# An S5 mixer stage reordered: one of four scans placed behind the first gate inputs, and its kernel products merged

## The diff under test

The inner sums (`kernels5`) become one matmul per state tile and part instead of four on 32-column strips. `m5` gets another layout and place: ten ScalarE copies instead of six and three fills, with the zeros written by GpSimd once the sums are done. The transposed inputs use two PSUM banks that the inputs of the later scans use too, so these two `drive` calls go behind the sums. A copy of one plane of `e5` moves from ScalarE to VectorE. Scans 0 to 2 run first; the low parts of the gate's weights and of the first three quarters of the gelu follow, and then scan 3. TensorE runs three quarters of `glu` before the last `carried`, both output products wait for both halves of their input, and the numbers of zero matmuls change.

```diff
--- before.py
+++ after.py
@@ -203,7 +203,7 @@
         rows = carve(18816, 5, P)
 
         lp = carve(0, 4, 2, 512)
-        m5 = [t.rearrange("p (o i n) -> p o i n", o=2, i=ST) for t in (carve(17792, 1024), y[:, 1, :])]
+        m5 = carve(9216, ST, P)
         zf = carve(11264, 4, SEQ)
         z2f = carve(12288, 4, SEQ)
         btmp = [carve(13312 + n * 1024, ST, CL * 16) for n in range(3)] + [
@@ -216,7 +216,6 @@
         u5 = y[:, 0, :].rearrange("p (i c) -> p i c", i=ST)
         mag4 = gpost[:, :].rearrange("p (i c) -> p i c", i=ST)
         bps = accf[:, 1536:2048].rearrange("p (r c i) -> p r i c", r=2, c=CH)
-        turned5 = (accf[:, 512:1024], wk[:, 3, :])
         w5u = [carve(4096 + r * 1024, ST, CL * 16) for r in range(2)]
         ush = carve(6144, 4, CL, NC)
         pw5 = sb("pw5", [P, 2, 5, 16])
@@ -535,6 +534,10 @@
             pool.wait_ge(S("lo_a"), 1)
             low_part(pool, G.tensor_tensor, Ring().at(1), "a", 2048)
             upto(1)
+            pool.wait_ge(S("kk_psum"), 1)
+            for k in range(3):
+                G.memset(m5[32 * k:32 * k + 32, :, 0:32 * (3 - k)], 0.0).then_inc(S("m5_zero"), 1)
+                pool.wait_ge(S("m5_zero"), k + 1)
             while ring.n <= 4:
                 ring.next()
             pool.wait_ge(S("lo_b"), 5)
@@ -766,7 +769,7 @@
                 if g >= 2:
                     pe.wait_ge(S("bt_ready"), g - 1)
                 for a in range(4):
-                    last = nc.tensor.transpose(turned5[r][:, a * P:(a + 1) * P], w5[:, r, 4 * q + a, :], ident)
+                    last = nc.tensor.transpose(wk[:, 2 + g % 2, a * P:(a + 1) * P], w5[:, r, 4 * q + a, :], ident)
                 last.then_inc(S("bt_psum"), 1)
 
             def drive(q):
@@ -783,10 +786,8 @@
                     if i % 2 == 0:
                         keep_busy(spare5, 1)
                     for r in range(2):
-                        for d in range(CL):
-                            ds = slice(32 * d, 32 * d + 32)
-                            mm(accf[ds, 1536 + i * 32:1568 + i * 32], w5[:, r, i, ds], ct5[:, r, i, :],
-                               start=(i == 0 and r == 0), stop=False, skip_group_check=True)
+                        mm(accf[:, 1536 + i * 32:1568 + i * 32], w5[:, r, i, :], ct5[:, r, i, :], start=(i == 0 and r == 0),
+                           stop=False, skip_group_check=True)
 
             def skip_added():
 
@@ -799,7 +800,7 @@
                 for o in range(CL):
                     for j in range(4):
                         i = 4 * q + j
-                        mm(accf[32 * j:32 * j + 32, Y5[q] + o * NC:Y5[q] + (o + 1) * NC], m5[o // 2][:, o % 2, i, :],
+                        mm(accf[32 * j:32 * j + 32, Y5[q] + o * NC:Y5[q] + (o + 1) * NC], m5[:, i, 32 * o:32 * o + 32],
                            u5[:, i, :], start=(q != 1 and o == 0), stop=False, skip_group_check=True)
 
             def carried(q):
@@ -853,52 +854,51 @@
             pe.wait_ge(S("ct_ready"), 1)
             turned_pair(0)
             kernels5(0)
-            keep_busy(spare5, 1)
+            keep_busy(spare5, 3)
             turned_pair(1)
             pe.wait_ge(S("u_ready"), 1)
             drive(0)
             keep_busy(spare5, 1)
             to_steps(1)
+            kernels5(1)
+            turned_pair(2)
             pe.wait_ge(S("bt_ready"), 4)
-            turned_pair(2)
             drive(1)
             keep_busy(spare5, 1)
-            kernels5(1)
             turned_pair(3)
             kernels5(2)
-            pe.wait_ge(S("u_ready"), 2)
-            pe.wait_ge(S("bt_ready"), 6)
-            keep_busy(spare5, 1)
-            drive(2)
             kernels5(3)
             skip_added()
-            keep_busy(spare5, 1)
+            pe.wait_ge(S("u_ready"), 2)
             pe.wait_ge(S("bt_ready"), 8)
-            drive(3)
-            keep_busy(spare5, 6)
+            for q in range(2, 4):
+                keep_busy(spare5, 1)
+                drive(q)
+            keep_busy(spare5, 10)
             pe.wait_ge(S("m5_ready"), 1)
+            pe.wait_ge(S("m5_zero"), 3)
             for q in range(4):
                 within(q)
                 keep_busy(spare5, 1)
             pe.wait_ge(S("q5_ready"), 1)
-            for q in range(4):
+            for q, n in enumerate((0, 1, 4)):
+                keep_busy(spare5, n)
                 carried(q)
-                keep_busy(spare5, 1)
-            keep_busy(spare5, 2)
-            glu_slot, _, glu_piece = ring.next()
+            keep_busy(spare5, 6)
+            glu_slot = arrived()
             for b in range(2):
                 mm(wk[:, b, :], zero_bf[:, 0:P], zero_bf[:, :], start=True, stop=False, skip_group_check=True)
-            pe.wait_ge(S("lo_a"), glu_piece + 1)
-            glu(glu_slot, 0)
-            glu(glu_slot, 1)
-            pe.wait_ge(S("lo_b"), glu_piece + 1)
-            glu(glu_slot, 2)
+            for k in range(3):
+                glu(glu_slot, k)
+            keep_busy(spare5, 4)
+            carried(3)
+            keep_busy(spare5, 5)
             last = glu(glu_slot, 3)
             used(last)
-            keep_busy(spare5, 12)
+            keep_busy(spare5, 17)
+            pe.wait_ge(S("z2_lo"), 2)
             for p in range(2):
                 s = arrived()
-                pe.wait_ge(S("z2_lo"), p + 1)
                 used(down(s, lambda kk: (XH[:, 4 + 2 * p + kk, :], XL[:, 4 + 2 * p + kk, :]), p == 1, first=p == 0))
 
             def mlp(layer):
@@ -1568,7 +1568,7 @@
                 for g in range(first, end):
                     q, r = g // 2, g % 2
                     act.wait_ge(S("bt_psum"), g + 1)
-                    A(wt5[:, 4 * q:4 * q + 4, r, :], turned5[r].rearrange("p (a n) -> p a n", a=4), ACT.Copy)\
+                    A(wt5[:, 4 * q:4 * q + 4, r, :], wk[:, 2 + r, :].rearrange("p (a n) -> p a n", a=4), ACT.Copy)\
                         .then_inc(S("bt_ready"), 1)
 
             act.wait_ge(S("ct_psum"), 1)
@@ -1597,8 +1597,6 @@
             A(e5[:, :, 0, :], e5[:, :, 2, :], ACT.Sin, scale=float(-2 * np.pi), bias=sm5[:, 12, 0:1]).then_inc(S("e5_ready"), 1)
             inputs_out(0, 2)
             to_steps(1)
-            act.wait_ge(S("e5_ready"), 1)
-            A(e5[:, :, 2, :], e5[:, :, 0, :], ACT.Copy).then_inc(S("e5_ready"), 1)
             inputs_out(2, 4)
 
             def outputs_padded(r):
@@ -1617,16 +1615,15 @@
             inputs_out(6, 8)
             act.wait_ge(S("q5_ready"), 1)
             load_gpre(1)
-            hi_to(3)
-            for o in range(3):
-                n = 32 * (CL - 1 - o)
-                A(m5[o // 2][0:n, o % 2, :, :], zero_bf[0:n, :].rearrange("p (i n) -> p i n", n=32), ACT.Copy)
+            hi_to(2)
             act.wait_ge(S("kk_psum"), 1)
             kk = accf[:, 1536:2048].rearrange("p (i n) -> p i n", n=32)
-            for o, d, n in ((3, 0, 128), (2, 0, 32), (2, 32, 32), (2, 64, 32), (1, 0, 64), (0, 0, 32)):
-                to = 32 * (CL - 1 - o) + d
-                last = A(m5[o // 2][to:to + n, o % 2, :, :], kk[d:d + n], ACT.Copy)
+            for k in range(CL):
+                s = CL - 1 - k
+                for o in range(s, CL):
+                    last = A(m5[32 * k:32 * k + 32, :, 32 * o:32 * o + 32], kk[32 * (o - s):32 * (o - s) + 32], ACT.Copy)
             last.then_inc(S("m5_ready"), 1)
+            hi_to(3)
             for first, end in ((0, 2), (2, 3), (3, 4)):
                 act.wait_ge(S("x5_used"), end)
                 act.wait_ge(S("x5_ready"), end)
@@ -1634,7 +1631,8 @@
                 steps.link(A(zf[:, qs, :], accf[:, at:at + (end - first) * SEQ].rearrange("p (q n) -> p q n", n=SEQ),
                              ACT.Gelu_apprx_tanh))
                 A(XH[:, qs, :], zf[:, qs, :], ACT.Copy).then_inc(S("z_hi"), 1)
-            hi_to(4)
+                if end == 3:
+                    hi_to(4)
             load_gpost(0)
 
             act.wait_ge(S("glu_psum"), 1)
@@ -2209,7 +2207,8 @@
                 TT(grid(qa), by_power(pw5[:, 0, 1:5, :]), every_power(cc5[:, r, :, :]), ALU.mult)
                 link(TT(grid(qb), by_power(pw5[:, 1, 1:5, :]), every_power(cc5[:, 1 - r, :, :]), ALU.mult))
                 TT(qa, qa, qb, ALU.add if r == 0 else ALU.subtract).then_inc(S("q5_half"), 1)
-            dve.wait_ge(S("e5_ready"), 2)
+            dve.wait_ge(S("e5_ready"), 1)
+            link(V.tensor_copy(e5[:, :, 2, :], e5[:, :, 0, :]))
             dve.wait_ge(S("mag4_ready"), 1)
 
             def planes(t):
@@ -2239,17 +2238,17 @@
                 dve.wait_ge(S("z_hi"), max(end - 1, 1))
                 TT(XL[:, bs, :], zf[:, bs, :], XH[:, bs, :].bitcast(F32), ALU.subtract).then_inc(S("z_lo"), 1)
 
-            for q in range(4):
+            for q in range(3):
                 scanned(q)
             dve.wait_ge(S("lo_a"), 2)
             dve.wait_ge(S("lo_b"), 2)
-            glu_slot, out_slot = ring.next(), ring.next()
-            lo_half(glu_slot, "a")
```

(6 more changed lines are left out.)

## What the kernel has to compute

```python
def s5_mixer(h, w_in, lam_re, lam_im, log_dt, b_re, b_im, c_re, c_im, d_skip, w_glu, w_out):
    u = (h @ w_in).reshape(bsz, seq, SSM_GROUPS, SSM_CH)          # 32 groups of 16 channels
    ...                                                           # abar, bbar from lam, dt, b
    bu_re = jnp.einsum('bsgc,gpc->bsgp', u, bbar_re)              # 64 complex states a group
    bu_im = jnp.einsum('bsgc,gpc->bsgp', u, bbar_im)
    ...
    _, _, xs_re, xs_im = lax.associative_scan(combine, (a_re, a_im, bu_re, bu_im), axis=1)
    y = (jnp.einsum('bsgp,gcp->bsgc', xs_re, c_re)
         - jnp.einsum('bsgp,gcp->bsgc', xs_im, c_im)
         + d_skip[None, None] * u)
    z = jax.nn.gelu(y.reshape(bsz, seq, SSM_WIDTH))
    z = z * jax.nn.sigmoid(z @ w_glu)
    return z @ w_out
```

## The kernel as it stood

| | |
|---|---|
| time, median of 3 | 1297.75 us (1296.74 to 1298.73) |
| profiled execution: its time, its span | 1296.74 us, 1294.9 us |
| TensorE matmuls (PE) busy | 1243.5 us (96%) |
| VectorE (DVE) busy | 946.5 us (73%) |
| ScalarE (ACT) busy | 669.5 us (52%) |
| GpSimd (POOL) busy | 422.2 us (33%) |
| mean granted TensorE clock, as a share of full speed | 0.992 |

### Its profile

How to read it: one execution, slowest core, us unless ns; L and a number is a source line. 1 busy time by engine, 2 the same in 40 slices (tenths; PEclk the granted TensorE clock), 3 DMA queues, 4 the chain that set the end, 5 groups by cost and what they waited for, 6 DMA issues and landing times.

```text
span 1294.9 us, 21608 instructions
## 1 busy us (share of the span) xinstructions
PE 1243.5 (96%) x8102; PEld 1063.0 (82%) x8133; DVE 946.5 (73%) x1438; ACT 669.5 (52%) x1104; POOL 422.2 (33%) x214
## 2 busy tenths in 40 slices
PE   6989999999989999999999999999999999999998
PEld 5767888877667788887878888798999967999997
DVE  7977677767964765566696655479998975799997
ACT  5855444445463544444545544365566643455553
POOL 3024544433212455553344322000000013354543
PEclk9999999999989999999999999999999999999999
DMA  8055656536114566653647532355555424466663
GB/s 234 19 180 184 195 175 201 187 107 195 66 66 130 184 196 190 186 188 99 197 145 233 158 98 69 95 151 156 150 157 166 138 73 131 128 185 184 188 193 114
DMA packets 166368, 197.12 MB, mean 152 GB/s; under 512 B 9981, under 2 KB 131325, under 8 KB 166269
## 3 DMA queue, kind: packets, MB, share of 16 engines
q1 hardware_dynamic: 164939, 191.48, 48.3%
q10 hardware_dynamic: 1362, 4.74, 1.1%
HBM read 195.14 MB, written 1.05 MB: 152 GB/s over the span
## 4 chain that ended last, share of the span: by engine, by line
PE 78%; DVE 14%; ACT 3%; DMA 3%; issue 2%; POOL 1%; SPq 0%; DVEq 0%; ACTq 0%
PE acc L698 23%; PE wk L650 9%; PE wk L612 8%; PE wk L613 8%; PE wk L614 8%; PE wk L652 5%; PE wk L1213 1%; PE acc L612 1%; PE acc L946 1%; PE acc L1239 1%; PE acc L614 1%; PE acc L613 1%; DVE LO L470 1%; PE wk L677 1%; DVE X L2058 1%
## 5 line engine op out<-in xcount | busy, mean ns | idle before, releaser
L470 POOL TENSOR_TENSOR LO<-raw,HI 128x1024 fp32r<-128x1024 f32 (+1 forms) x158 | 393.2, 2496 | 584.2 <-ACT HI L1458 496.0
L1458 ACT ACTIVATE HI<-raw 128x1024 fp32r<-128x1024 f32 (+3 forms) x382 | 365.3, 995 | 131.0 <-PE acc L698 38.9
L470 DVE TENSOR_TENSOR LO<-raw,HI 128x1024 fp32r<-128x1024 f32 (+1 forms) x156 | 222.4, 1429 | 88.1 <-ACT HI L1458 87.8
L612 PE MATMUL wk<-X,HI 128*128 128x256 f32 x784 | 225.2, 287 | 3.0 <-ACT arena L1906 1.7
L613 PE MATMUL wk<-X,HI 128*128 128x256 f32 x784 | 222.3, 284 | 0.0
L614 PE MATMUL wk<-X,LO 128*128 128x256 f32 x784 | 222.2, 283 | 0.0
L650 PE MATMUL wk<-X,HI 128*128 128x512 f32 x512 | 182.3, 399 | 2.3 <-DVE X L2058 2.3
L612 PEld LDWEIGHTS wk<-X,HI 128*128 128x128 f32 x784 | 150.8, 192 | 6.2 <-issue 3.3
L613 PEld LDWEIGHTS wk<-X,HI 128*128 128x128 f32 x784 | 150.9, 193 | 1.0
L614 PEld LDWEIGHTS wk<-X,LO 128*128 128x128 f32 x784 | 150.8, 192 | 0.0
L652 PE MATMUL wk<-X,LO 128*128 128x256 f32 x512 | 143.5, 280 | 0.0
(11 more groups left out here) (402 smaller groups left out, 2120.7 us busy)
## 6 DMA issues: line engine op xcount, KB each, us to landing
raw<-in_mlp_w SPq DMA_DIRECT2D x128, 512.0 KB, 3.9
raw<-in_w_in SPq DMA_DIRECT2D x100, 512.0 KB, 4.6
raw<-in_w_up SPq DMA_DIRECT2D x44, 512.0 KB, 4.0
raw<-in_w_down SPq DMA_DIRECT2D x44, 256.0 KB, 3.2
raw<-in_att_w_in SPq DMA_DIRECT2D x16, 512.0 KB, 4.3
raw<-in_w_ssd_proj SPq DMA_DIRECT2D x16, 512.0 KB, 3.8
raw<-in_att_w_out SPq DMA_DIRECT2D x8, 512.0 KB, 3.8
raw<-in_w_out SPq DMA_DIRECT2D x8, 512.0 KB, 4.2
```

Source lines behind the costliest of these rows:

```text
L470: tensor_tensor(LO[:, s, cs], raw[:, s % 2, "ab".index(part), 0:m], HI[:, s, cs].bitcast(F32), ALU.subtract).then_inc(S(f"lo_{part}"), 1)
L612: mm(o, lh, rh, start=start, stop=False, skip_group_check=skip)
L1458: A(HI[:, s, j * m:(j + 1) * m], raw[:, s % 2, j, 0:m], ACT.Copy).then_inc(S(f"hi_{part}"), 1)
```

## Timing with the edit

Change in run time: +0.55%.

| | before | after |
|---|---|---|
| median of 7 runs | 1297.8 us (1296.3 to 1299.65) | 1303.11 us (1300.06 to 1310.62) |
| ratio, 95% interval | | 1.0055 [1.0033, 1.0078] |
| profiled execution: its time, its span | 1296.74 us, 1294.9 us | 1303.93 us, 1302.1 us |
| mean granted TensorE clock there | 0.992 | 0.993 |
| TensorE matmuls busy | 1243.5 us | 1251.2 us |

The changed kernel is slower by 0.55%, about 7.1 us. The ratio is that of the means (1305.03 us over 39 runs of the changed kernel, 1297.92 over seven of before); the two medians of seven differ by less, 5.3 us. The profiled spans differ by 7.2 us, and so do the times at which ScalarE starts on the gate (83.09 - 75.89). From the gate to the first matmul of the MLP it is 27.17 us (83.09 to 110.26) against 26.88 (75.89 to 102.77). So practically the whole loss lies ahead of the gate.

What follows compares the result with a forecast made beforehand. It took scan 3, hanging on the chain through m5, to bound the changed stage; sums, copies, products, carried quarters, gelu and scan put the gate 3.6 to 4.6 us later than 75.89, giving 1301.6 us, range 1297.6 to 1304.2.

Steps and rivals of the forecast that it cites:

- VectorE's scans set the end of the stage before: Stage ahead of the gate, before the change: four gapless VectorE scans, the last ending at 66.50, gate 9.4 us later.
- The inner sums end at 54.8: Inner sums on TensorE: ready at 56.7 before; moving one drive of 1.89 us behind them makes that about 54.8.
- its strongest rival: Merged sums finish by 49, scan 3 starts by 65, gate 2 us early, about 1295 us; chance of faster 0.12.
- Ten copies take 6.0 us: ScalarE's copies to m5: four take 2.38 us, so ten take 6.0, and m5 is ready near 60.8.
- Scan 3 starts when the gelu of quarter 2 is split, and the gate follows 4 us after the scan: VectorE, then the gate: gelu and splits end near 71.1, scan 3 at 76.5, gate at 80.5, or 79.5 with faster sums.
- What follows shifts with the gate: After the gate: output products and next load start from it and shift with it, 3.6 to 4.6 us later, nothing absorbing it.

## Afterwards

### Why the prediction had the direction and missed the size

The prediction was slower by 3.9 us, 1301.6 us, with a range up to 1304.2. Measured, by the ratio of 1.0055, it was slower by about 7.1 us, or 1304.9.

**The main cause.** Two things add. The path through the chunk matrix (the inner sums on TensorE, ScalarE's copies of them to m5, the products within chunks, which TensorE makes with m5) became 4.05 us longer: these products begin at 64.41 instead of 60.36. And scan 3, which was hidden behind TensorE's own queue, was put on that path. That made the stretch from these products to the gate (ScalarE's first instruction on it) 18.68 us instead of 15.53. In three other kernels with the new order this stretch was 18.58 to 18.80 us, and 15.65 with the old order put back into the changed kernel, all counted without the pause that TensorE made in most of them (told at the end). Two other kernels with the old order took 17.16 and 17.86 us by the same count: in one the granted clock was 0.71 for 5 us of the stretch, in the other ScalarE waited for weights that landed late. With the strips, the old m5 and the old order put back together, the changed kernel took 0.9995 [0.9978, 1.0013] of the time before. So the three hold the loss; how the time divides between them is less sure than the stretches in the traces.

**"VectorE's scans set the end of the stage before": wrong.** This was the first step of the prediction, read from the chain of waits, which runs through the scans up to 66.50. Timeline of TensorE in the kernel before:

```profile
65.33 1.09 PE L810 MATMUL acc<-arena 128*32 128x63 f32 x64 [0.25 <-issue]
66.67 0.74 PE L810 MATMUL acc<-arena 128*32 128x63 f32 x37 [0.25 <-DVE arena L2235]
67.67 0.63 PE L810 MATMUL acc<-arena 128*32 128x63 f32 x27 [0.26 <-issue]
68.56 1.09 PE L810 MATMUL acc<-arena 128*32 128x63 f32 x64 [0.25 <-issue]
```

These are the carried quarters 1, 2 (in two parts) and 3: the products that add what earlier chunks carry, a quarter of the states at a time. What began at 66.67 is quarter 2, and it needs scan 2, done at about 61. Scan 3 ended at 66.50 by chance at the same time, and the view named it as the releaser. There was not even a wait: the program has a zero matmul between two quarters, and here they follow each other at 1.34 us (65.33 to 66.67) without a record of it, just as they do with one. In the changed kernel with the old m5 put back the record is there, and it is 1.34 us as well (66.30 to 67.64):

```profile
66.30 1.09 PE L807 MATMUL acc<-arena 128*32 128x63 f32 x64
67.32 0.39 PE L676 MATMUL acc<-zero_bf 128*128 128x512 bf16 x1
67.64 1.17 PE L807 MATMUL acc<-arena 128*32 128x63 f32 x64
```

So the 0.25 us that stand as idle at 65.33 and 66.67 are the place of a matmul without a record. Quarter 3, which does need scan 3, began at 68.56, 2.06 us after it, behind quarter 2. TensorE had its queue full from the products within chunks at 60.36 to the gate. When the sums alone were merged in the kernel before, scan 3 ended 1.25 us later while the products within chunks moved by 3.12 us, and the scan's quarter began 3.66 us after the scan. So the change took work out of a tail that scan 3 didn't open. The forecast time didn't rest on this step, as it was added up along the path through m5.

**"The inner sums end at 54.8": wrong, and the size of the miss.** The prediction moved one drive of 1.89 us behind the sums and took nothing for merging them; its strongest rival even had the merged sums end earlier, by 49. The copies began at 58.35. Four strips of 32 columns in 0.39 us a pair of tiles became 0.81 us merged; over eight pairs that is 3.4 us. With the zero matmul that goes with each pair it is 0.71 and 1.03 us, or 2.6 us over eight. TensorE's weight loads were busy for the whole 0.81 us of a merged pair and for 0.35 of the 0.39 us of a pair in strips. With the strips put back alone the copies began 2.88 us earlier, and the kernel took 1.0028 [1.0010, 1.0046] of before. With the sums merged alone in the kernel before it took 1.0042 [1.0025, 1.0059]. The Trainium skill, in the section Theoretical Speedup of "TensorEngine Tiling (Array Packing)", gives up to four times the speed where a small dimension is 32 or less. Here, with 32 columns moving, the strips were 2.1 times as fast (0.39 us against 0.81), so the trace agrees with the direction and stays below that bound.

**"Ten copies take 6.0 us": right.** They took 5.98 against 3.58 for six. With the old six copies in the changed kernel, and two zero matmuls ahead of the products instead of ten, the gate came 1.83 us earlier in the trace; that kernel's timed runs (1.0067 [1.0053, 1.0081]) don't show it.

**"Scan 3 starts when the gelu of quarter 2 is split, and the gate follows 4 us after the scan": right.** From the products within chunks to scan 3 it was 9.49 us (64.41 to 73.90; the prediction had 10.1). The scan took 5.5 us, the gate came 3.68 us after its end. So the forecast had this stretch 0.8 us too long (19.5 instead of 18.68), which by luck took back a part of the sums' miss. Shifted by the late sums, the prediction's own steps give 83 to 84: it forecast 79.5 to 80.5, the copies began 3.55 us later than it had them, and the gate came at 83.09.

**"What follows shifts with the gate": right.** The first matmul of the MLP moved by 7.49 us and the span by 7.2.

**What stays open.** With the strips, the old m5 and the old order put back, the drives that stayed behind the sums made a buffer free 2 us later in the one traced execution, and the gate came 2.44 us later than before; the time doesn't show it. The new order put alone into the kernel before cost between -0.6 and 3.1 us (1.0010 [0.9995, 1.0024]); the 3.15 us are the trace's. What the copies cost in time isn't shown.

### What to carry to other kernels

A link in the chain of waits says which event came last, not which one the instruction needed: before work is moved out from behind an engine, look up which quarter or tile the released instruction is, and whether the one that needs the last event starts right after it or stands in its own queue. A job that ends two microseconds before its reader looks for it is hidden, and putting it behind something else lays it open. Fewer and larger matmuls needn't be shorter than many small ones (0.81 us against 0.39 here): price the merge from the rows of both shapes.

### What the runs showed of the hardware

- Sixteen matmuls on four column strips of the array (128 x 32 weights, 32 columns moving) took 0.39 us; the same sums in four matmuls with 128 x 128 weights took 0.81 us.
- A copy of 32 partitions x 512 took ScalarE as long as one of 128 x 512: in the kernel before one of 128, one of 64 and four of 32 partitions took 0.58 to 0.59 us each, and the ten of 32 after the change 0.60 us apart.
- TensorE paused inside a carried quarter, at a matmul that waited for no semaphore that the profile shows: 0.26 us in the kernel before, and 0.49, 0.53, 0.99, 1.95 and 2.17 us in five of the others. In each of the six a load of 16 KB on the queue that the profile calls q8 instruction ended 1.28 to 1.41 us before TensorE went on (at 66.39 before the 67.67 of the kernel before, at 72.92 before 74.33 where the sums alone were merged). That fits a wait for instructions; no run tested it.
- The granted clock fell to half speed (1.2 of 2.4 GHz) from 58 to 66 us in one execution, with TensorE busy 7.95 of the 8 us ahead of it; two drives took 3.51 and 3.52 us there instead of 1.89 each.
